# A two-layer decoder step: sample results stored singly and loaded together, the S5 norm's squares in the experts' end, recurrence inputs by chunk, the last expert weight unit in quarters

## What was changed

Six things are changed. The four stores of sample results are issued as each result is there, one wait follows, and then the eight loads. The copies of the turned mixer output are shared between ScalarE (even groups) and VectorE (odd groups), and ScalarE's switch to the square root comes behind them. The last of the 96 weight units of each layer is loaded in four quarters, and the last expert's second product waits for each quarter. The squares of the S5 phase's norm are taken at the end of the experts' phase before it, as each tile's sum is complete, and GpSimd clears its padded table only after that norm. The inputs of the recurrence are laid out by chunk (128 numbers side by side for each step, where before there were steps of 40 numbers between them), and what belongs to the sample chunks is copied to a place of its own. The swap product then covers only the 32 prompt chunks.

```diff
@@ even_mixer_phase, SyncE
-                def attention_leaves(i, m):
-
-                    sp.wait_ge(S["s_out"], i + 1)
-                    sp.dma_start(k.d["smix"][m], so[:, m]).then_inc(S["s_stored"], 16)
-                    sp.wait_ge(S["s_stored"], 16 * (i + 1))
+                def attention_lands(m):
+
                     for j in range(2):
                         n = 2 * m + j
                         sp.dma_start(mix[DSEQ * n:DSEQ * (n + 1), 2, 0:512].rearrange("t (h e) -> t h e", h=H),
...
                 for i, m in enumerate(PAIR_ORDER):
-                    attention_leaves(i, m)
+                    sp.wait_ge(S["s_out"], i + 1)
+                    sp.dma_start(k.d["smix"][m], so[:, m]).then_inc(S["s_stored"], 16)
+                sp.wait_ge(S["s_stored"], 16 * PAIRS)
+                for m in range(PAIRS):
+                    attention_lands(m)
                 sp.wait_ge(S["x_back"], 32)
@@ out_proj_phase
+        def mix_copy(eng, copy, m, made):
+            t, g = m // 3, m % 3
+            eng.wait_ge(turned, m + 1)
+            copy(mixT[:, 4 * g:4 * g + 4, P * t:P * t + ROWS[t]],
+                 pt[:, m % 2].rearrange("p (c n) -> p c n", c=4)[:, :, 0:ROWS[t]]).then_inc(made, 1)
...
                     if m >= 2:
-                        pe.wait_ge(copied, m - 1)
+                        pe.wait_ge(copied_v if m % 2 else copied_a, m // 2)
...
             @block.scalar
             def _(act):
+                for m in range(0, 9, 2):
+                    mix_copy(act, nc.scalar.copy, m, copied_a)
                 act.wait_ge(nr.made, 1)
                 nr.warm(ACT.Sqrt)
-                for m in range(9):
-                    t, g = m // 3, m % 3
-                    act.wait_ge(turned, m + 1)
-                    nc.scalar.copy(mixT[:, 4 * g:4 * g + 4, P * t:P * t + ROWS[t]],
-                                   pt[:, m % 2].rearrange("p (c n) -> p c n", c=4)[:, :, 0:ROWS[t]]).then_inc(copied, 1)
...
+                for m in range(1, 9, 2):
+                    mix_copy(dve, nc.vector.tensor_copy, m, copied_v)
                 add(1, 0, 0)
@@ WeightRing
+    def load_in_pieces(self, sp, unit, ready):
+
+        whole, slot = self.source(unit // UNITS, unit % UNITS), self.slots[unit % RING]
+        n = 4096 // len(ready)
+        for j, landed in enumerate(ready):
+            sp.dma_start(slot[:, n * j:n * (j + 1)], whole[:, n * j:n * (j + 1)]).then_inc(landed, 16)
@@ experts_phase
-        def down_products(w2):
+        def down_products(pe, w2, landed=None):
             for j in range(4):
+                if landed:
+                    pe.wait_ge(landed[j], 16)
                 for q in range(STRIPS):
...
-                    ring.load(sp, unit)
+                    if unit < UNITS * NE - 1:
+                        ring.load(sp, unit)
+                    else:
+                        ring.load_in_pieces(sp, unit, last_pieces)
...
-                    ring.wait(pe, UNITS * b + 2)
-                    down_products(units[2]).then_inc(y_done, 1)
+                    if b < NE - 1:
+                        ring.wait(pe, UNITS * b + 2)
+                        down_products(pe, units[2]).then_inc(y_done, 1)
+                    else:
+                        down_products(pe, units[2], last_pieces).then_inc(y_done, 1)
...
+                if not final:
+                    act.wait_ge(blank, 1)
+                    for t in range(TILES):
+                        act.wait_ge(added, NO * (QUADS - 1) + min(2 * t + 2, NO))
+                        S.activation(xn[0:ROWS[t], t, :], k.h[0:ROWS[t], t, :], ACT.Square,
+                                     accum_out=route["ss"][0:ROWS[t], t:t + 1]).then_inc(squared, 1)
@@ s5_phase
-        cv = cc[:].rearrange("p (a g q) -> p a g q", a=2, q=NCH)
+        late = cc[:, 0:NC2].rearrange("p (g q) -> p g q", q=NCH)[:, :, PCH:]
+        cq = flat[:, 20480:24576].rearrange("p (a q g) -> p a q g", a=2, g=G5)
...
-        FS_DVE = (0, 1, 5, 7, 9, 11, 13, 15)
+        FS_DVE = (4, 5, 6, 7, 9, 11, 13, 15)
...
         def leave(eng, copy, b, done):
 
             eng.wait_ge(q["contrib"], min(3 * b + 3, 16))
-            lo, n = lot(b)
-            copy(cc[:, lo:lo + n], ps[:, 2 + b, 0:n]).then_inc(q[done], 1)
+            g, n = lot(b)
+            new = ps[:, 2 + b, 0:n * NCH].rearrange("p (g q) -> p g q", q=NCH)
+            copy(cq[:, 0, :, g], new[:, :, 0:PCH].rearrange("p g q -> p q g"))
+            copy(late[:, g], new[:, :, PCH:]).then_inc(q[done], 1)
 
         def swapped_out(eng, copy, b):
             eng.wait_ge(q["swapped"], b + 1)
-            lo, n = lot(b)
-            copy(cc[:, NC2 + lo:NC2 + lo + n], ps[:, 2 + b, 0:n]).then_inc(q["icc_ok"], 1)
+            g, n = lot(b)
+            copy(cq[:, 1, :, g], ps[:, 2 + b, 0:n * PCH].rearrange("p (q g) -> p q g", q=PCH)).then_inc(q["icc_ok"], 1)
...
                 G.tensor_copy(b0, fs.rearrange("p (g s c) -> p g s c", s=CH, c=C5)[:, :, 0, :]).then_inc(q["b0_ok"], 1)
+                pool.wait_ge(q["normed"], TILES)
                 own.do(G.memset(pad, 0.0))
...
-                    lo, n = lot(b)
-                    nc.tensor.matmul(ps[:, 2 + b, 0:n], sw[:], cc[:, lo:lo + n], start=True, stop=True).then_inc(q["swapped"], 1)
+                    g, n = lot(b)
+                    nc.tensor.matmul(ps[:, 2 + b, 0:n * PCH], sw[:], cq[:, 0, :, g], start=True, stop=True).then_inc(q["swapped"], 1)
...
             @block.scalar
             def _(act):
-                act.wait_ge(q["cleared"], 1)
-                S.activation(rstd[:, 3:4], ss[:, 3:4], ACT.Sqrt)
-                for t in range(TILES):
-                    r = ROWS[t]
-                    S.activation(xn[0:r, t, :], k.h[0:r, t, :], ACT.Square, accum_out=ss[0:r, t:t + 1]).then_inc(q["squared"], 1)
                 act.wait_ge(q["inverted"], 1)
...
-                V.memset(ss[:], 1.0).then_inc(q["cleared"], 1)
-                for m in FS_DVE[:2]:
-                    fs_back(dve, V.tensor_copy, m, "back_v")
-                dve.wait_ge(q["squared"], TILES)
                 own.do(V.tensor_scalar(ss[:], ss[:], 1.0 / D, EPS, ALU.mult, ALU.add))
...
-                for m in FS_DVE[2:4]:
+                for m in FS_DVE[:4]:
                     fs_back(dve, V.tensor_copy, m, "back_v")
...
-                    own.do(tt(t0, t0, cv[:, :, :, n], ALU.add))
+                    own.do(tt(t0, t0, cq[:, :, n], ALU.add))
```

More of the change, by code:

```diff
@@ L1360, in out_proj_phase @@
         w_ready = [k.sem(f"wo_ready{n}") for n in range(LOTS)]
-        turned, copied, done = k.sem("mix_turned"), k.sem("mix_copied"), k.sem("op_done")
+        turned, copied_a, copied_v, done = (k.sem(n) for n in ("mix_turned", "mix_copied_a", "mix_copied_v", "op_done"))
+        def mix_copy(eng, copy, m, made):
[3 more added lines that the diff above has]
+                 pt[:, m % 2].rearrange("p (c n) -> p c n", c=4)[:, :, 0:ROWS[t]]).then_inc(made, 1)
         with nc.Block() as block:
@@ L1400, in _ @@
                     last.then_inc(turned, 1)
-                pe.wait_ge(copied, 9)
+                pe.wait_ge(copied_a, 5)
+                pe.wait_ge(copied_v, 4)
                 for n in range(LOTS):
@@ L1518, in moe_route @@
         "cnt": sb("cnt", [P, NE]), "pick": sb("pick_first", [P, TILES, P]), "gain": sb("gain_rows", [P, KC]),
-        "ge": sb("ge", [P, TILES, GROUPS]), "ee": sb("ee", [P, TILES]),
+        "ge": sb("ge", [P, TILES, GROUPS]), "ee": sb("ee", [P, TILES]), "ss": sb("ss_next", [P, 4]),
     }
@@ L1848, in experts_phase @@
         own_s, mixed = k.sem("e_own"), k.sem("e_mixed")
+        last_pieces = [k.sem(f"e_last_piece{j}") for j in range(4)]
         picked, gathered, xcopied_v, xcopied_a = (k.sem("e_" + n) for n in "picked gathered xcopied_v xcopied_a".split())
@@ L1866, in experts_phase @@
         PER_MORE = 21
+        blank, squared = k.sem("e_blank"), k.sem("e_squared")
         if final:
@@ L2037, in extra @@
                     pe.wait_ge(m_copied, b + 1)
-                    down_products(spare[2]).then_inc(m_y, 1)
+                    down_products(pe, spare[2]).then_inc(m_y, 1)
                     pe.wait_ge(m_ycopied, b + 1)
@@ L2310, in _ @@
                     V.memset(f_ss[:], 1.0).then_inc(f_blank, 1)
+                else:
+                    V.memset(route["ss"][:], 1.0).then_inc(blank, 1)
                 row_leave(0)
@@ L2354, in _, with s5_phase @@
                     f_scale(2)
-def s5_phase(k, place, arena, early, zT, glu):
+def s5_phase(k, place, arena, early, zT, glu, ss):
     nc = k.nc
@@ L2386, in s5_phase @@
         b0 = cc[:, NC2:NC2 + G5 * C5].rearrange("p (g c) -> p g c", c=C5)
-        cv = cc[:].rearrange("p (a g q) -> p a g q", a=2, q=NCH)
+        late = cc[:, 0:NC2].rearrange("p (g q) -> p g q", q=NCH)[:, :, PCH:]
+        cq = flat[:, 20480:24576].rearrange("p (a q g) -> p a q g", a=2, g=G5)
         a8, dcol, sw, dd = sb("a8", [P, 2, G5]), sb("dcol", [P, KC]), sb("sw", [P, P]), sb("dd", [P, KC, 64])
```

(12 more changed lines are left out.)

## What the kernel has to compute

```python
def _s5_mixer(u, s0_re, s0_im, lam_re, lam_im, log_dt, b_re, b_im, c_re, c_im, d_skip, w_glu, b_glu):
...
    A_re, A_im, X_re, X_im = lax.associative_scan(_complex_affine_combine, (a_re, a_im, bu_re, bu_im), axis=1)
...
    y = (jnp.einsum('gcp,ntgp->ntgc', c_re.astype(f32), x_re)
         - jnp.einsum('gcp,ntgp->ntgc', c_im.astype(f32), x_im)).reshape(n, t, D_MODEL)
    y = y + d_skip.astype(f32) * uf
    zg = jax.nn.gelu(y)
    hg = zg @ w_glu.astype(f32) + b_glu.astype(f32)
...
def _hier_moe(x, w_group, b_group, w_expert, b_expert, w13, w2):
...
    def run_block(args):
        toks, e = args
        hb = xf[toks] @ w13[e]
        return (jax.nn.silu(hb[:, :D_EXPERT]) * hb[:, D_EXPERT:]) @ w2[e]
...
def reference(...):
    for li in range(DEPTH):
        xn_p = _rms(hp, norm1[li])
        if li % 2 == 0:
            o_p, kk, vv, st = _even_mixer(...)   # block-sparse attention and retention, one output projection
        else:
            o_p, a_re, a_im = _s5_mixer(...)
        hp = hp + o_p
        hp = hp + _hier_moe(_rms(hp, norm2[li]), ...)
    y_prompt = _rms(hp, norm_f)
```

## Where the time went without the edit

| what | value |
| --- | --- |
| median of three runs | 1451.46 us (1451.26 to 1456.35) |
| the profiled execution | 1455.78 us, span 1453.7 us |
| mean granted TensorE clock | 0.894 |
| busy PE, DVE, ACT, POOL | 1168.2, 491.9, 252.9, 187.4 us |
| DMA | 482.83 MB, 331 GB/s from and to HBM over the span; 424 to 428 GB/s in nearly all slices of the two experts' phases |

### One profiled run, no edit

The page is one execution under the profiler, slowest core; times in us unless marked ns, Lnnn a source line. Parts: engine busy times, 40 slices in busy tenths (PEclk is TensorE's granted clock), DMA queues, the critical chain, the costliest instruction groups (busy, mean ns, idle before and its releaser), DMA issues. The chain is left out here.

```text
span 1453.7 us, 26301 instructions
## 1 busy us (share of the span) xinstructions
PE 1168.2 (80%) x11355; PEld 664.3 (46%) x11355; DVE 491.9 (34%) x1300; ACT 252.9 (17%) x567; POOL 187.4 (13%) x162
## 2 busy tenths in 40 slices
PE   7989986989977777777766878998987776977665
PEld 4545564444644344344333656444544343543332
DVE  5335255034342313223124393354333312223123
ACT  2011143131111010110102263132111010110102
POOL 0899971000000000000003001000000000000000
PEclk9999998998998888999786897998999787998987
DMA  7536466959999999999995316737999999999994
GB/s 267 196 126 216 160 212 225 358 222 380 424 428 427 426 427 424 428 426 426 429 426 214 132 52 217 297 129 318 427 426 427 428 425 426 426 427 427 427 427 181
DMA packets 72189, 482.83 MB, mean 332 GB/s; under 512 B 16242, under 2 KB 34290, under 8 KB 46466
## 3 DMA queue, kind: packets, MB, share of 16 engines
q1 hardware_dynamic: 63922, 466.24, 77.9%
q0 software_dynamic: 2976, 11.08, 2.1%
q10 hardware_dynamic: 5168, 3.74, 0.9%
HBM read 466.65 MB, written 14.39 MB: 331 GB/s over the span
## 5 line engine op out<-in xcount | busy, mean ns | idle before, releaser
L1887 PE MATMUL gu<-arena,xgT_e 128*32 128x256 f32 x4096 | 282.1, 428 | 110.0 <-DMA arena<-in_moe_w 94.3
L1887 PEld LDWEIGHTS gu<-arena,xgT_e 128*32 128x32 f32 x4096 | 143.6, 121 | 237.6 <-issue 91.5
L1903 PE MATMUL yps<-arena,hidT_e 128*32 128x256 f32 x2048 | 155.0, 454 | 46.5 <-DVE hidT_e L2329 33.4
L2321 DVE TENSOR_TENSOR hid_e<-gu,act_g_e 64x256 f32<-64x256 f32 x64 | 38.4, 599 | 300.4 <-ACT act_g_e L2122 299.1
L729 PE MATMUL z_ps<-win_ring,xT 128*128 128x384 f32 x384 | 131.7, 501 | 8.9 <-DMA win_ring<-in_w_in_even 8.9
L1903 PEld LDWEIGHTS yps<-arena,hidT_e 128*32 128x32 f32 x2048 | 72.3, 125 | 98.1 <-DVE hidT_e L2329 48.3
L729 PEld LDWEIGHTS z_ps<-win_ring,xT 128*128 128x128 f32 x384 | 73.8, 196 | 59.0 <-DMA win_ring<-in_w_in_even 8.9
L2333 DVE COPY token_rows<-yps 32x256 f32<-32x256 f32 x64 | 26.5, 415 | 171.8 <-PE yps L1903 171.8
L2122 ACT ACTIVATE act_g_e<-gu 64x256 f32<-64x256 f32 x64 | 24.0, 375 | 338.5 <-PE gu L1887 338.5
L2130 ACT COPY token_rows<-yps 32x256 f32<-32x256 f32 x64 | 23.3, 364 | 321.8 <-PE yps L1903 321.8
L1895 PE MATMUL hps<-ident,hid_e 32*64 32x32 f32 x1024 | 44.0, 226 | 41.6 <-DVE hid_e L2321 41.4
(11 more groups left out here) (443 smaller groups left out, 1328.9 us busy)
## 6 DMA issues: line engine op xcount, KB each, us to landing
arena<-in_moe_w SPq DMA_DIRECT2D x192, 2048.0 KB, 36.9
win_ring<-in_w_in_even SPq DMA_DIRECT2D x11, 1536.0 KB, 11.1
arena<-in_s_w_glu SPq DMA_DIRECT2D x4, 2048.0 KB, 10.9
arena<-in_w_out_even SPq DMA_DIRECT2D x4, 1536.0 KB, 12.0
scratch_s_cs<-w_cs POOLq DMA_DIRECT2D x8, 576.0 KB, 4.3
arena<-scratch_s_cs SPq DMA_DIRECT2D x1, 4608.0 KB, 15.2
scratch_s_fs<-token_rows POOLq DMA_DIRECT2D x8, 512.0 KB, 3.3
arena<-scratch_s_fs SPq DMA_DIRECT2D x1, 4096.0 KB, 38.0
```

The lines of the kernel that those rows point to most:

```text
L1887: last = nc.tensor.matmul(out[STRIP[q], 0:WIDE], x[:, c, :], units[half][:, at:at + WIDE], start=c == 0, stop=c == KC - 1)
L1903: last = nc.tensor.matmul(yps[STRIP[q], 0:WIDE], hidT[:, j, :], w2[:, at:at + WIDE], start=j == 0, stop=j == 3)
L2321: V.tensor_tensor(by_turn(hid[HI, :]), columns(gu[b % 2][HI, 0:WIDE]), columns(act_g[HI, :]), ALU.mult).then_inc(hidden, 1)
```

## Expected

The weight stream bounds both experts' phases but starts only when the phase before lets go, so shorter chains and tails come off the whole: 2.7 + 1.6 + 2.2 + 2.7 + 1.3 + 1.2 + 3.5 = 15.2 us, giving 1436 us, between 1430 and 1444.

## On the chip

Run time went down by 0.65%.

The changed kernel took 1445.77 us (median of 8, 1436.23 to 1448.66) against 1453.87 us (median of 8, 1451.26 to 1456.35): ratio 0.9935, 95% interval 0.9914 to 0.9956. In a later comparison it took 1443.88 us (median of 6) against 1454.42 us (median of 11), ratio 0.9922 (0.9902 to 0.9943). It is faster by 8 to 11 us. Forecast were 15.2 us; the forecast range of 1430 to 1444 us does not hold the first median and just holds the second.

The account below looks back on a forecast made before the run.

Parts of the forecast that it names:

- the stores: Attention's end: sample results stored singly and loaded together end near 248.1 instead of 250.8, 2.7 us less.
- the shared copies: Output projection's start: two engines copying, no table switch ahead, so its products start about 1.6 us earlier.
- the quarters: End of each layer's experts: about a quarter of 3.64 us remains behind the landing; 2.7 us less (layer 1), 2.2 (layer 0).
- S5: Phase between the layers' experts: gains from its norm (1.3 us), its swap (1.2) and its 32 strided adds (3.5).
- nothing of it hides behind another wait, since the stream of each layer moves with its start: Whole kernel: all 15.2 us of the summed terms come off the total time.
- the shorter add: S5's 32 recurrence steps: the add takes 0.29 us side by side instead of 0.40 strided, 3.5 us in all.
- the swap: S5's swap covers four fifths of its columns, 6.69 to 5.4 us: 1.2 us net of the second copies.
- the norm: S5's start: squares leave the chain, the 4.82 us pass shrinks without GpSimd; after costs about 1.3 us net.
- the four group copies behind the norm: S5: copies now standing behind the norm, counted against its gain, which leaves about 1.3 us net.

Follow-up runs that it names:

- the repeat: The whole change run again, beside the kernel before on the same chip: 1443.88 us, ratio 0.9922 (0.9902 to 0.9943).

## Looking back

### Why the prediction was right or wrong

**The direction was right, the size too large.** Forecast were 15.2 us; measured 8.1 us by medians and 9.4 by the ratio, and 10.5 and 11.3 in the repeat. The main cause of the measured gain is the S5 phase: from its first DMA issue to the first product that needs the recurrence's states it takes 78.7 and 78.9 us in the two traces of the changed kernel and 89.4 before, less 1.2 us that the moved squares add ahead of it, 9.4 us net. With the S5 parts alone, each in a kernel of its own, the times fell by 8.4 us (the norm's squares moved and GpSimd's clearing held back) and 5.4 us (the recurrence's inputs laid out by chunk), and with both together by 7.0 (interval 4.4 to 9.7); these do not add up, and the traces give 8.0 for the two together (89.4 to 80.2, less 1.2). Of the 15.2 us, 9.2 were put on the stores, the shared copies and the quarters, and these gave some 3 to 4, not clear of the noise: alone, the stores with the shared copies took 2.3 us off (interval from 4.8 faster to 0.1 slower), the quarters 0.9 (from 2.8 faster to 1.0 slower). S5, forecast at 6.0 us, gave more than that, so the forecast's total is nearer than its terms were: two errors of opposite sign partly cancel.

**The failed step: "nothing of it hides behind another wait, since the stream of each layer moves with its start".** By it each of the 9.2 us outside S5 was to come off the whole. It fails for what comes off the end of a stream. TensorE's and GpSimd's first work in S5 needs a load of 4 MB that is issued behind the last weight unit. The load's microseconds from issue to landing, in the kernel before and after:

```profile
arena<-scratch_s_fs SPq DMA_DIRECT2D x1, 4096.0 KB, 38.0
```

```profile
arena<-scratch_s_fs SPq DMA_DIRECT2D x1, 4096.0 KB, 32.5
```

The issues are at 747.54 and 754.48, so it lands at 785.5 and 787.0. In all eight traces this is 465.0 to 465.8 us after the issue of layer 0's late weight units (those issued when the output projection ends), with and without the quarters. Before, S5 started at 786.6, so only 1.1 us could be gained by ending layer 0 sooner, where the quarters were to give 2.2. With the quarters alone S5 started at 782.6, and TensorE and GpSimd stood until 785.2. In the changed kernel S5 starts 0.1 us behind the landing, and 1.2 us behind it in the repeat, where the last sums of layer 0 took 9.3 us instead of 7.3.

**The quarters were mis-sized, too: 2.7 us forecast in layer 1, none measured.** The forecast took off three quarters of the 3.64 us that the last expert's second product takes. But the product waits for two things, the last weight unit and the hidden values (its input from the expert's first products), and these were there only 1.0 us before the product began (1432.55 to 1433.55). In the kernel before:

```profile
1432.26 0.29 DVE L2329 COPY hidT_e<-hps 128x128 f32<-128x128 f32 x1 [0.76 <-PE hps L1895]
1433.55 3.62 PE L1903 MATMUL yps<-arena,hidT_e 128*32 128x256 f32 x32 [1.34 <-DMA arena<-in_moe_w]
```

Of the wait of 1.34 us, 0.39 remain when only the hidden values are waited for, so the product can start 0.95 us sooner and no more. Layer 1 then kept nothing of it. From the hidden values to the product's end the changed kernel needs 3.1 us against 4.6, but the eight products that follow take 5.63 us instead of 3.90: over them the granted clock is 0.69, where it was 1.00 before. With the quarters alone, the same way takes 3.6 us and the products that follow are as fast as before, but the hidden values came 0.9 us later in the phase. The phase is 457.0 to 457.8 us long in all eight traces, 457.2 and 457.3 in the changed kernel.

**The stores together: 2.7 us forecast, 0.8 in the traces; the term was read from one trace.** There the last sample result was ready at 243.8 and the next phase started 7.5 us later. The old way, in which SyncE waits for each store before it loads, is bound by its own three round trips behind the first store: the next phase starts 54.9 to 55.3 us after this one in five traces of kernels with the old stores, while the last result comes anywhere from 47.4 to 50.5 us after that start, by the same code. The kernel before had the earliest of eight. What the stores together gave is 0.8 us over the traces (54.3 against 55.1).

**The shared copies: 1.6 us forecast, none measured.** With two engines copying, the first projection product still comes 8.0 us after the phase's start (7.9 before). The term assumed that the copies of the turned blocks set the pace. TensorE does, which turns them: its granted clock is 0.69 in this stretch in the kernel before and in the changed one, one group of four blocks follows the other in 0.85 to 0.96 us, and a second copying engine only waits longer (up to 1.23 us for a block, where ScalarE alone mostly waited 0.3). The views by stretch (busy time and count of each engine, granted clock, DMA share, GB/s), before and then after:

```profile
236.00:252.00 16.00, 4.33 (x86) 2.65 (x79) 7.00 (x13) 3.91 (x9) 0.67 (x4) 0.81 0.58 164
252.00:261.00 9.00, 8.40 (x38) 6.26 (x37) 0.00 (x0) 5.31 (x11) 1.12 (x8) 0.69 0.98 375
```

```profile
236.00:252.00 16.00, 7.25 (x95) 2.91 (x87) 7.09 (x13) 3.92 (x8) 0.00 (x0) 0.61 0.60 168
252.00:261.00 9.00, 8.00 (x37) 6.40 (x38) 2.50 (x4) 3.47 (x6) 1.79 (x11) 0.69 0.91 344
```

The first line of each also shows where the changed kernel's attention lost its 3 us: clock 0.61 instead of 0.81, and the kernel with the layout alone has 0.61 there too, with the old attention code.

**S5: right in kind, the norm too small.** The forecast had 6.0 us for S5: 3.5 from the shorter add, 1.2 from the swap, 1.3 from the norm. The add gave 3.7 (0.40 to 0.28 us, 32 times), the same in all four traces that have it. The swap with the products that feed it gave 1.3 to 1.4 in the changed kernel, but 3.1 in the kernel with the layout alone and nothing in that with both S5 parts, whose swap ran at a clock of 0.60; so near 1.2 is in part luck. The norm gave 5.5 us, 4.3 after the squares' 1.2; its 1.3 is the term of S5 that was mis-sized. The forecast let the four group copies behind the norm take most of the gain back. They took 1.0 (from the norm's end to the first turned token block 2.6 us instead of 1.6), and the turning of the token blocks with its copies then went 1.4 us faster; the clock was 0.74 instead of 0.56 between 787 and 800. The norm itself ends 5.1 us earlier after the phase's start (5.3 against 10.3), of which 1.15 is the pass over the rows.

That pass, 4.82 us before, runs beside GpSimd copies and products; with the clearing held back until the norm is done, and GpSimd's copies and products behind it, GpSimd is idle under the pass, and it takes 3.67. By the Trainium skill, page "SBUF — State Buffer", section "Who interferes with whom", a VectorE instruction with two inputs in SBUF contends with a GpSimd instruction that reads SBUF and not with one that only writes it. The traces agree as far as they go: 4.82 us in the kernel before and 4.0 us in the kernel with only the stores and shared copies, both with GpSimd's copies and products beside the pass, and 3.67 with GpSimd idle. What parts 4.82 from 4.0 was not tried.

**The base was low.** The forecast started from 1451.46 us, a median of three; eight runs gave 1453.87. That is 2.4 us of the distance between 1436 and 1445.8, and it is chance, no step of the argument.

What stays open: whether the stores, the shared copies and the quarters are worth the 3.6 us by which the whole was faster than its S5 parts. The spans of the two traces are 1.0 us apart, and stages with the same code differ by up to 3 us between traces. Nor is it shown why the norm's part alone was timed 8.4 us faster where its trace accounts for 4.3; that trace is of the slowest of its five executions.

### What to carry to other kernels

Before cutting the tail of a stream, look for what else is queued behind it and who needs that first: here 1.1 us was all there was to gain in layer 0. What an earlier transfer can give is bounded by the next thing that its user waits for (0.95 us here), and not by the length of the instruction that uses it (3.64). And before a slack is booked as gain, ask which of its two ends moves from run to run: take it from several traces, or from the chain that bounds it.

### What the runs showed of the hardware

- A VectorE add of 128x128 numbers of 32 bits took 0.40 us when its second input was read at steps of 40 numbers and 0.28 us when it lay in two runs of 64 numbers side by side (32 of 32, within 0.01 us of 0.40 and of 0.28).
- The same code runs at different clocks in different executions: the sample attention had a granted clock of 0.61, 0.61 and 0.81 over the same 16 us in three traces, and took 50.5, 50.5 and 47.4 us. The Trainium skill, page "TensorE: Matmul & The Clock Gate", section "What's actually happening", says the same of the number of slow matmuls at a kernel's start; the traces here agree for phases in the middle.
- A VectorE scaling of 128x4 numbers took 1.05 us in the changed kernel beside a GpSimd copy of 128x1024, and both ended within 0.05 us of each other; it took 0.35 us in the kernel before and 0.17 in the one with only the stores and shared copies. In the kernel with only the quarters it took 1.83 us beside a GpSimd clearing of 128x4096, and again both ended within 0.05 us. The table load of 1.28 us on ScalarE ends at the same time as the reciprocal behind it (788.4), so this costs nothing here.
- With the last weight unit issued as four pieces in place of one, the next issue on SyncE took 1.1 to 2.2 us instead of 0.33 and the two behind it 4.2 to 4.7 us each instead of 0.43, and the 4 MB were issued 5 to 7 us later; they landed no later against the stream.
